# Branch normalization's weights on GpSimd, one silu pass on ScalarE, and rescheduled loads and small stages

**Profiler page.** One profiled execution on the slowest core, in us unless ns is written; L12 is line 12 of the kernel. 1 busy time (PEld: TensorE's weight loads), 2 busy tenths in 40 slices (PEclk: granted clock), 3 DMA queues, 4 the chain that ended last, 5 costly groups with the idle time before them and its releaser, 6 DMA issues.

```text
span 1324.1 us, 19498 instructions; the slowest of 8 cores (1312.9 to 1324.1 us)
## 1 busy us (share of the span) xinstructions
PE 1024.3 (77%) x5788; PEld 532.3 (40%) x5788; DVE 751.9 (57%) x1131; ACT 597.9 (45%) x1139; POOL 276.0 (21%) x299
## 2 busy tenths in 40 slices
PE   0596987898766767677566695887797799999994
PEld 0353544554333434334334342443343344444441
DVE  6445877593664755663245663376333655555576
ACT  2232322455666575677666534255555111111454
POOL 1014634534114101310122100284300000000000
PEclk9997999899888887798867887898898899999997
DMA  9969966755233223142637760600322373221121
GB/s 163 232 165 113 121 126 89 102 118 126 69 71 76 61 65 81 29 83 71 115 78 126 142 147 11 212 1 1 96 39 57 64 141 66 49 48 17 64 80 80
DMA packets 58260, 119.02 MB, mean 90 GB/s; under 512 B 28464, under 2 KB 38448, under 8 KB 54064
## 3 DMA queue, kind: packets, MB, share of 16 engines
q0 software_dynamic: 8496, 47.39, 23.0%
q1 hardware_dynamic: 49664, 70.39, 22.1%
HBM read 133.29 MB, written 31.85 MB: 125 GB/s over the span
## 4 chain that ended last, share of the span: by engine, by line
PE 41%; DVE 20%; ACT 15%; issue 13%; DMA 8%; DVEq 1%; another core or an unknown queue 1%; ACTq 0%; SPq 0%; POOL 0%; POOLq 0%
PE ps L1117 13%; PE ps L804 7%; PE ps L1088 4%; DMA xres<-xin 3%; ACT junk L1138 3%; PE ps L973 3%; PE ps L848 3%; PE ps L859 3%; ACT L1138 2%; PE ps L877 2%; DVE resid L1493 2%; DMA yn<-ybN 2%; ACT Y L1199 2%; DVE vs L1943 1%; DVE yv L1485 1%
## 5 line engine op out<-in xcount | busy, mean ns | idle before, releaser
L1117 PE MATMUL ps<-yaT,wslot 128*128 128x512 bf16 x768 | 169.0, 380 | 0.0
L804 PE MATMUL ps<-hT,wslot 128*128 128x512 bf16 x576 | 137.2, 400 | 31.3 <-DMA wslot<-wglu 11.5
L1138 ACT ACTIVATE tuA<-ps 128x512 f32<-128x512 f32 x96 | 57.3, 597 | 185.6 <-PE ps L1117 143.1
L859 PE MATMUL ps<-rawpad,diagA 128*128 128x256 bf16 (+1 forms) x256 | 62.8, 401 | 67.1 <-ACT xaT L1138 36.4
L1117 PEld LDWEIGHTS ps<-yaT,wslot 128*128 128x128 bf16 x768 | 74.7, 98 | 87.8 <-issue 1.4
L848 PE MATMUL ps<-hT,wslot 128*128 128x512 bf16 x384 | 97.0, 410 | 14.4 <-DVE state L1485 7.3
L1138 ACT ACT_TABLE_LOAD x54 | 69.3, 1283 | 76.6 <-PE ps L1117 18.1
L804 PEld LDWEIGHTS ps<-hT,wslot 128*128 128x128 bf16 x576 | 58.0, 102 | 108.4 <-issue 49.9
L1088 PE MATMUL ps<-wslot,yaT 128*128 128x512 bf16 x384 | 89.2, 394 | 14.8 <-ACT yaT L1138 7.7
L407 POOL TENSOR_TENSOR wts<-m16h,wtab 128x640 bf16<-128x640 bf16 x64 | 83.5, 1335 | 66.5 <-DMA xs<-xres 57.5
L1485 DVE TENSOR_TENSOR Lf<-Lf,Lb 128x512 f32<-128x512 f32 x48 | 34.2, 713 | 96.2 <-ACT Lb L1138 96.2
(11 more groups left out here) (239 smaller groups left out, 2020.3 us busy)
## 6 DMA issues: line engine op xcount, KB each, us to landing
wslot<-ada POOLq DMA_DIRECT2D x8, 1024.0 KB, 11.9
wslot<-wug POOLq DMA_DIRECT2D x16, 512.0 KB, 5.1
Y<-Yc SPq DMA_DIRECT2D x8, 784.0 KB, 9.0
Y<-Y SPq DMA_DIRECT2D x8, 784.0 KB, 7.4
xres<-xin SPq DMA_DIRECT2D x12, 512.0 KB, 44.9
wslot<-wglu POOLq DMA_DIRECT2D x8, 768.0 KB, 17.2
yout<-resid SPq DMA_DIRECT2D x12, 512.0 KB, 2.6
xs<-xres SPq DMA_DIRECT2D x8, 512.0 KB, 10.0
```

What stands on the lines that cost most here:

```text
L804: i = e.matmul(p, w[:, k, j * 128:(j + 1) * 128], hT[:, k, tb * 512:(tb + 1) * 512], start=(k == 0), stop=(k == 7))
L859: i = e.matmul(p[:, 0:n], diagA[jt % 2][:, k, :], rawpad[jt % 2][:, base + k:base + k + n], start=(k == 0), stop=(k == 3))
L1117: i = e.matmul(p, w[:, k, j * 128:(j + 1) * 128], yaT[k // 2][:, k % 2, tb * 512:(tb + 1) * 512], start=(k == 0), stop=(k == 7))
L1138: return e.activation(out, in_, fn, **kw).then_inc(*M.up(sem, done))
```

**Starting point.**

| | before |
|---|---|
| measured, median of 3 | 1317.58 us |
| profiled execution | 1325.6 us, span of its slowest core 1324.1 us |
| TensorE matmuls busy | 1024.3 us, 77% |
| VectorE busy | 751.9 us, 57% |
| ScalarE busy | 597.9 us, 45%, of it 54 table loads 69.3 us |
| GpSimd busy | 276.0 us, 21% |
| chain that ended last, by engine | TensorE 41%, VectorE 20%, ScalarE 15%, issue 13%, DMA 8% |
| square of a whole branch tile on ScalarE, 128x1568 float32 | 1510 ns |
| VectorE's scaling of such a tile | 1786 ns |
| on that chain, near the end | transfer of lnb, 4.84 us at 1224.84 us |

**Task.**

```python
def conformer_conv_mixer(pb, p):          # layer 0, branch B
    val, glu_gate, gate = jnp.split(pb, 3, axis=-1)
    u = val * jax.nn.sigmoid(glu_gate)
    u = depthwise_conv(u, p["b_conv_w"], p["b_conv_b"], 15, 15)
    u = jax.nn.silu(layer_norm(u, p["b_ln_g"], p["b_ln_b"]))
    return u * jax.nn.silu(gate)

def even_layer(x, cond, h0f, h0b, p):     # layer 0
    shift, scale, gate = adaln(cond, p["ada_w"], p["ada_b"])
    proj = (x * (1 + scale) + shift) @ p["w_in"]
    ya, hf, hb = ssd_mixer(proj[..., :A_IN], h0f, h0b, p)
    yb = conformer_conv_mixer(proj[..., A_IN:], p)
    y = jnp.concatenate([ya, yb], axis=-1) @ p["w_out"]
    return layer_norm(ALPHA * x + gate * y, p["ln_g"], p["ln_b"]), hf, hb

def chunk_gmlp_mixer(pc, p):              # layer 1
    u, v, gate = jnp.split(pc, 3, axis=-1)
    v = layer_norm(v, p["c_ln_g"], p["c_ln_b"])
    s = jnp.einsum("gij,bcjgd->bcigd", p["c_ws"], chunks(v)) + p["c_bs"]
    return u * s * jax.nn.silu(gate)      # then gate * (.. @ w_out), residual, layer norm
```

**Modification.**

- Branch normalization: VectorE scales and shifts tile ct two steps ahead of its silu (it was one), GpSimd multiplies the whole 128 x 1568 tile by its weights and adds its biases in the step between, and ScalarE does one silu over the tile. The steps of the silus are moved.
- The reordering of the branch's result (`in_order`) moves from ScalarE to VectorE.
- The GLU weights get a third buffer; tile 2's block is loaded behind the table of convolution weights.
- ybT1 is loaded with ybT0, before the residual tiles.
- In layer 1's v stage, ScalarE does the copy of a tile before the squares of the tile before it. The gate matmuls of layer 1 come ahead of the last v tiles, and the K matmuls and sums come in the second and third of the four v blocks.
- The last layer norm's weights are loaded after ("gated", 15, 0) and waited for after the first residual.
- Some buffers get other lifetimes, and the placement of buffers another seed.

```diff
@@ buffers and loads
-    We = [kt(A.buf("We%d" % i, 8 * 512, BF16, 9, 10)) for i in range(2)]
+    We = [kt(A.buf("We%d" % i, 8 * 512, BF16, 8, 10)) for i in range(2)]
+    wg = A.buf("wg", 8 * 384, BF16, 0, 1)
-        loads["glu", ct] = (block(wflat[ct % 2], 384), wglu_d[ct])
+        loads["glu", ct] = (block((wflat + [wg])[ct % 3], 384), wglu_d[ct])
-            loads["ada", L, blk] = (block(wflat[blk - 4], 512), ada_d[L][blk])
+            loads["ada", L, blk] = (We[blk - 4] if L else block(wflat[blk - 4], 512), ada_d[L][blk])
-    NORMS = (1, 3, 6, 10, 13, 15, 18, 22)
+    NORMS = (2, 4, 7, 10, 14, 16, 19, 22)
@@ GpSimd
+        def branch_affine(ct):
+            y, blks = Y[ct % 2], slice(ct * 8, ct * 8 + 8)
+            e.wait_ge(*M.at(("bnorm", ct)))
+            tt(y, y, P("blngq", blks.start, blks.stop).unsqueeze(2).broadcast_to([128, 8, NPOS]), ALU.mult, ("bweight", ct), "bln_pool")
+            e.wait_ge(*M.at(("bweight", ct)))
+            tt(y, y, P("blnbq", blks.start, blks.stop).unsqueeze(2).broadcast_to([128, 8, NPOS]), ALU.add, ("baffine", ct), "bln_pool")
...
+        load(("glu", 2), "wg")
...
+        e.wait_ge(*M.at(("tr", 2, 7)))
         toeplitz(0, 0)
-        load(("glu", 2), "w0", ("w used", ("glu", 0)))
-        load(("glu", 3), "w1", ("w used", ("glu", 1)))
+        load(("glu", 3), "w0", ("w used", ("glu", 0)))
+        load(("glu", 4), "w1", ("w used", ("glu", 1)))
...
+            if n + 1 in NORMS:
+                branch_affine(NORMS.index(n + 1))
...
+            if i == 7:
+                load(("ada", 1, 4), "we0", ("out", 0, NT - 1, 1))
+                load(("ada", 1, 5), "we1")
-        load(("ada", 1, 4), "w0", ("w used", ("v", 2)))
-        load(("ada", 1, 5), "w1", ("w used", ("v", 3)))
@@ transfers on SyncE
         load_branch(0)
+        load_branch(1)
         for i in range(4):
             load_resid(i)
         e.wait_ge(*M.at(("yaT", 23)))
-        load_branch(1)
...
-        e.wait_ge(*M.at(("gated", 15, 2)))
+        e.wait_ge(*M.at(("gated", 15, 0)))
         for j, n in enumerate(("lng1", "lnb1")):
@@ TensorE
+        ada(1, 4)
+        ada(1, 5)
         tr1(5)
...
+            if vb == 1:
+                e.wait_ge(*M.at("wsT"))
+                for gq in range(4):
+                    p, _ = open_bank(("K", gq), ("Kt", gq))
+                    for j in range(4):
+                        i = e.matmul(p[:, j * 128:(j + 1) * 128], cb16["ones"], wsTb[:, gq * 4 + j, :], start=True, stop=True)
+                    i.then_inc(*M.up("K_mm", ("K", gq)))
-        e.wait_ge(*M.at("wsT"))
-        for gq in range(4):
-            p, _ = open_bank(("K", gq), ("Kt", gq))
-            for j in range(4):
-                i = e.matmul(p[:, j * 128:(j + 1) * 128], cb16["ones"], wsTb[:, gq * 4 + j, :], start=True, stop=True)
-            i.then_inc(*M.up("K_mm", ("K", gq)))
-        ada(1, 4)
-        ada(1, 5)
@@ ScalarE
         def branch_silu(ct):
-            e.wait_ge(*M.at(("bnorm", ct)))
-            for b in range(8):
-                blk = ct * 8 + b
-                c = Y[ct % 2][:, b, :]
-                i = e.activation(c, c, AF.Silu, bias=P("blnbq", blk, blk + 1), scale=P("blngq", blk, blk + 1))
-            i.then_inc(*M.up("bln_act", ("bsilu", ct)))
+            e.wait_ge(*M.at(("baffine", ct)))
+            act(Y[ct % 2], Y[ct % 2], AF.Silu, ("bsilu", ct), "bln_act")
-            if 25 <= n < 33:
-                in_order(n - 25)
...
         for i in range(10):
-            v_tile(0, i, before)
-            before = (0, i)
+            v_tile(0, i)
+            if i:
+                v_squares(0, i - 1, before)
+                before = (0, i - 1)
@@ VectorE
+            if 25 <= n < 33:
+                in_order(n - 25)
-            if n + 1 in NORMS:
-                branch_norm(NORMS.index(n + 1))
+            if n + 2 in NORMS:
+                branch_norm(NORMS.index(n + 2))
...
+                if vb == 2 and i < 4:
+                    spatial_sums(i)
-        e.wait_ge(*M.at("bsB"))
-        for gq in range(4):
-            e.wait_ge(*M.at(("K", gq)))
...
-        for blk in (4, 5):
-            gates(1, blk)
-
-        e.wait_ge(*M.at(("gate", 1, 5, 1)))
...
         e.wait_ge(*M.at(("gated", 15, 2)))
-        e.wait_ge(*M.at(("lnB", 1)))
         for c in range(NT + 1):
             if c < NT:
                 residual(1, c, c)
             if c:
+                if c == 1:
+                    e.wait_ge(*M.at(("lnB", 1)))
```

More of the change, by code:

```diff
@@ L26 @@
 NWT = 16
-LUCK = 14
+LUCK = 19
 ROFF = [2, 261, 520]
@@ L212, in emit @@
     V = A.buf("V", NT * 2048, BF16, 8, 10).rearrange("p (c g d) -> p c g d", c=NT, g=16)
-    We = [kt(A.buf("We%d" % i, 8 * 512, BF16, 9, 10)) for i in range(2)]
-    Kt = A.buf("Kt", 2048, F32, 8, 9).rearrange("p (g i) -> p g i", g=16)
-    bsB = A.buf("bsB", 2048, F32, 8, 8)
-    wsTb = A.buf("wsTb", 2048, BF16, 8, 9).rearrange("p (g i) -> p g i", g=16)
+    We = [kt(A.buf("We%d" % i, 8 * 512, BF16, 8, 10)) for i in range(2)]
+    bsB = A.buf("bsB", 2048, F32, 7, 9)
+    Kt = bsB.rearrange("p (g i) -> p g i", g=16)
+    wsTb = A.buf("wsTb", 2048, BF16, 7, 9).rearrange("p (g i) -> p g i", g=16)
     ugT = A.buf("ugT", NTOK, F32, 9, 9)
@@ L226, in emit @@
     Wo = [[kt(A.buf("Wo%d%d" % (h, nh), 8 * 512, BF16, 5, 7)) for nh in range(2)] for h in range(2)]
-    ybT = {tb: kt(A.buf("ybT%d" % tb, 8 * 512, BF16, 6 if tb == 0 else 7, 7)) for tb in range(3)}
+    ybT = {tb: kt(A.buf("ybT%d" % tb, 8 * 512, BF16, 6 if tb < 2 else 7, 7)) for tb in range(3)}
     ybP = wflat[1][:, 2048:2048 + 8 * NPOS].rearrange("p (q m) -> p q m", q=8)
@@ L233, in emit @@
     bcl = [[A.buf("bcl%d_%d" % (k, r), 128, BF16, 6, 8) for r in range(2)] for k in range(8)]
-    adabg = {0: tmpb[0], 1: A.buf("adabg1", D, F32, 8, 8)}
+    adabg = {0: tmpb[0], 1: A.buf("adabg1", D, F32, 7, 8)}
     wx = A.buf("wx", 8 * 512, BF16, 4.2, 4.2)
@@ L246, in emit @@
     Dshort = A.buf("Dshort", 2 * 32, F32, 0, 4.2).rearrange("p (s d h) -> p s d h", s=2, d=2)
-    normw = [A.buf("normw%d" % q, 256, F32, 4, 6) for q in range(2)]
+    normw = [A.buf("normw%d" % q, 256, F32, 4, (5, 6)[q]) for q in range(2)]
     NEGM = {d: A.buf("NEGM" + d, 128, BF16, 0, 6) for d in "fb"}
[L250 to L256, removed]
+    x_tok = [ct3(A.buf("x_tok%d" % q, NT * 256, BF16, (1.5, 4)[q], (4.2, 6)[q])) for q in range(2)]
+    BT = [A.buf("BT%d" % q, NTOK, BF16, (1.5, 4)[q], (4.2, 6)[q]) for q in range(2)]
+    CT = [A.buf("CT%d" % q, NTOK, BF16, (1.5, 4)[q], (4.2, 6)[q]) for q in range(2)]
+    B_tok = ct3(A.buf("B_tok", NT * 128, BF16, 1.5, 5))
+    rawpad = [A.buf("rawpad%d" % q, RL + 3, BF16, 1.5, 4.2) for q in range(2)]
+    diagA = [A.buf("diagA%d" % q, 4 * 128, BF16, 1.5, 4.2).rearrange("p (k c) -> p k c", k=4) for q in range(2)]
+    xaT = [A.buf("xaT%d" % q, NTOK, BF16, 1.5, 4.2) for q in range(2)]
     HINL = ct3(A.buf("HINL", 8 * 512, BF16, 3, 6), 8)
-    HINS = [[A.buf("HINS%d%d" % (q, s), 512, BF16, 3, 6) for s in range(2)] for q in range(2)]
+    HINS = [[A.buf("HINS%d%d" % (q, s), 512, BF16, (3, 4)[q], (4.2, 6)[q]) for s in range(2)] for q in range(2)]
     zs = ct3(A.buf("zs", 4 * 512, F32, 3, 6), 4)
@@ L275, in emit @@
     junk = A.buf("junk", D, BF16, 6, 10)
[L277 to L283, removed]
-    acS = A.buf("acS", NTOK, BF16, 0, 2)
-    nlf = A.buf("nlf", 512, F32, 0, 1)
@@ L286, in emit @@
[L286 to L292, removed]
@@ L293, in emit @@
-    wtab = A.buf("wtab", 64 * 40, BF16, 0, 1)
-    m16h = A.buf("m16h", 128, BF16, 0, 1)
-    wts = [A.buf("wts%d" % q, 640, BF16, 1, 1).rearrange("p (s a c) -> p s a c", s=5, a=8) for q in range(NWT)]
+    wg = A.buf("wg", 8 * 384, BF16, 0, 1)
+    dtw = kt(A.buf("dtw", 8 * 32, BF16, 0, 1.5))
+    dtall = ct3(A.buf("dtall", NT * 32, F32, 0, 1.5))
+    dtA = ct3(A.buf("dtA", NT * 32, F32, 0, 1.5))
+    lndt = ct3(A.buf("lndt", NT * 32, F32, 0, 1.5))
+    dt3 = A.buf("dt3", 4 * 192, F32, 0, 1.5).rearrange("p (c v s h) -> p c v s h", c=4, v=2, s=3)
@@ new lines, in emit @@
+    lnd3 = A.buf("lnd3", 4 * 96, F32, 0, 1.5).rearrange("p (c s h) -> p c s h", c=4, s=3)
+    acS = A.buf("acS", NTOK, BF16, 0, 2)
+    nlf = A.buf("nlf", 512, F32, 0, 1.5)
+    rem = [A.buf("rem%d" % v, 512, F32, 0, 1.5) for v in range(2)]
+    midb = [A.buf("midb%d" % v, 512, BF16, 0, 1.5) for v in range(2)]
+    tsA = [A.buf("tsA%d" % q, 512, F32, 0, 1.5) for q in range(2)]
+    ub = [A.buf("ub%d" % q, 8 * XW, BF16, 0, 1.5).rearrange("p (q m) -> p q m", q=8) for q in range(2)]
+    sgp = [A.buf("sgp%d" % q, 8 * NPOS, BF16, 0, 1.5).rearrange("p (q m) -> p q m", q=8) for q in range(2)]
@@ L296, in emit @@
+    Xb = [A.buf("Xb%d" % q, 8 * XW, BF16, 1, 1.5).rearrange("p (b m) -> p b m", b=8) for q in range(3)]
+    wtab = A.buf("wtab", 64 * 40, BF16, 0, 1.5)
+    m16h = A.buf("m16h", 128, BF16, 0, 1.5)
+    wts = [A.buf("wts%d" % q, 640, BF16, 1, 1.5).rearrange("p (s a c) -> p s a c", s=5, a=8) for q in range(NWT)]
```

(111 more changed lines are left out.)

**Outcome.** Run time went down by 4.0%.

The changed kernel takes 1265.34 us (median of 4 runs, 1263.22 to 1268.98); the kernel before, timed beside it, 1317.95 us. The ratio is 0.9603, 95% interval 0.9572 to 0.9634, so it is about 52 us faster. The profiled execution took 1263.55 us, with a span of 1261.9 us. The forecast was 1283 us, range 1265 to 1303. In some executions of every kernel a part of the cores is granted a lower clock and the time is longer: medians here leave them out, and as the kernel before shows this mildly beside the last two experiments (1327.5 us, with about half its cores at a clock of 0.88 instead of 0.90, where it took 1319.88 us beside the first four), all six are compared with the 1319.88 us.

A forecast was written before the change was run, and what follows sets the result against it. TensorE, busy 77% of the span, was taken to bound the kernel through its gaps. Gains of 8 + 10 + 5 + 14 + 3 = 40 us, less 5, gave 35: 1317.6 - 35 = 1283 us, range 1265 to 1303.

The forecast's parts named there:

- the largest term: End of layer 1's v stage: ScalarE keeps up with TensorE, u group 0 fills the gap; 14 us gained.
- GpSimd's passes lie off the path: Scan: GpSimd's 16 passes, 3.9 us each and 62 us in all, run a step ahead of the silus.
- the moved gate matmuls land in a stretch that is already busy: Layer 1's v stage: about 7 us of gate matmuls move to where TensorE is busy 66.3 of 68 us.
- The scan: ScalarE loses at least 34 us of work; of TensorE's 36.4 us wait for xaT only part returns: 10 us.
- its strongest way to the slow side: Scan: GpSimd's 7.8 us pairs slow VectorE and delay GpSimd's products, eight tiles at about 5 us; ends near 1325 us.
- The reordering: Scan: VectorE takes over ScalarE's reordering, 17.3 us in its larger group, within the 10 us counted for the scan.
- GLU weights: GLU stage: a third block loaded early removes TensorE's 11.5 us wait but competes with x; 8 us gained.
- ybT: ybT1 comes earlier; of TensorE's 9.3 us wait, 5 us gained.
- The last layer norm's weights: Before the last residuals: of a 4.84 us wait for lnb in the chain, 3 us gained.
- The deduction of 5 us: Taken off the 40 us sum of gains for the tighter branch pipeline and VectorE's extra reordering.
- a tighter branch pipeline: Branch normalization: its norm follows the reload by a step less; shares the 5 us deduction with VectorE's extra reordering.

The follow-up runs named there:

- the last two experiments: The changed kernel without GpSimd's weight and bias passes, 1248.49 us; the changed kernel with only the reordering back on ScalarE, 1281.23 us.
- the first four: The changed kernel with parts undone: layer 1's part, ratio 0.9805; only ScalarE's v-stage order, 0.9739; silus and reordering, 0.9697; only the silus, 0.9605.

**Why the prediction was right, and where it was short.**

The forecast was faster, to 1283 us; it came to 1265.34. The gain was 52 us where 35 were forecast. The direction held, and so did the mechanism of the largest term; two statements did not: that GpSimd's passes lie off the path, and that the moved gate matmuls land in a stretch that is already busy. The time lies 0.3 us inside the range of 1265 to 1303, and that it lies inside at all is luck.

The main cause of the outcome is the end of layer 1's v stage. With the v stage's order on ScalarE and the place of the K matmuls and gates undone, and all else as changed, the kernel took 1293 to 1295 us, 27 us more than changed and half of the gain. In the kernel before, ScalarE copied a tile, waited 0.9 us for VectorE's sum, and squared the same tile, 2.06 us a tile; TensorE makes a tile in 1.73 us where nothing holds it. So ScalarE was 12 us behind when the last v matmul ended, and TensorE met K matmuls, gates and a wait of 9.2 us for the sums Kt before the first u matmul. The timeline before shows one tile on ScalarE and VectorE (start us, us, engine):

```profile
1008.39 0.59 ACT L1138 ACTIVATE V<-ps 128x512 bf16<-128x512 f32 x1
...
1009.08 0.69 DVE L1943 TENSOR_REDUCE vs<-ps 128x1 f32<-128x512 f32 x1 [1.37 <-ACT V L1138]
1009.87 0.60 ACT L1138 ACTIVATE tuA<-ps 128x512 f32<-128x512 f32 x1 [0.89 <-DVE vs L1943]
1010.36 0.19 ACT L1138 ACTIVATION_READ_ACCUMULATOR tuA<-ps 128x1 f32 x1
1010.46 0.59 ACT L1138 ACTIVATE V<-ps 128x512 bf16<-128x512 f32 x1
```

The timeline after shows the square of the tile before run straight behind the copy, and ScalarE waiting for TensorE:

```profile
970.74 0.60 ACT L1162 ACTIVATE V<-ps 128x512 bf16<-128x512 f32 x1 [0.55 <-PE ps L1111]
971.23 0.59 ACT L1162 ACTIVATE tuA<-ps 128x512 f32<-128x512 f32 x1
971.43 0.69 DVE L1987 TENSOR_REDUCE vs<-ps 128x1 f32<-128x512 f32 x1 [1.03 <-ACT V L1162]
971.71 0.20 ACT L1162 ACTIVATION_READ_ACCUMULATOR tuA<-ps 128x1 f32 x1
972.46 0.60 ACT L1162 ACTIVATE V<-ps 128x512 bf16<-128x512 f32 x1 [0.55 <-PE ps L1111]
```

Three of TensorE's waits in these stages before (total us, times, longest):

```profile
PE ps L746 <- DVE Kt L1493: 9.2, 1, 9.2
PE ps L1088 <- ACT yaT L1138: 7.7, 1, 7.7
PE ps L1107 <- ACT tuA L1138: 5.2, 4, 1.7
```

After, the first and the third have gone from the list, and the second reads:

```profile
PE ps L1111 <- ACT yaT L1162: 1.5, 1, 1.5
```

Point by point:

- The end of the v stage was put at 14 us and measured 27. That ScalarE's lag opens the gap was right; the term was mis-sized. It named 16 us of idle time and the low clock (0.74 in the gap; over the v stage 0.88 before and 0.97 after) and still counted less than the idle time alone. TensorE was idle for 35.4 us of the v and u stages before and for 16.1 after, some of it matmul records that the trace lacks. With ScalarE's order alone undone the kernel was 18 us slower, so the order is the larger part.
- The rest of that term is where the moved matmuls land. The prediction had the gates' 7 us of matmuls land in the stretch in which TensorE is busy 66.3 of 68 us. They stand earlier, at 897 us of the trace after, ahead of the last transposes. At that place, between 905 and 942 us of the trace before, TensorE was busy 22.5 of 36.8 us and waited 7.7 us for copies (yaT). That wait is 1.5 us after, 2.1 with only ScalarE's order undone, and 7.2 with the gates back at the end. The placement was not undone alone; by difference it gives some 9 us by time.
- The scan was put at 10 us and is 19 us shorter in the trace (472.8 to 453.8; the median of the eight cores says the same). Undoing both the silus and the reordering cost 12 us by time and 13.5 in the scan; the 5.5 us left belong to what else changed in it and were not isolated. The silus' moved steps are a candidate: the kernel before makes 58 table loads on ScalarE (54, and 4 at the silus' own line), 1.28 us each, the changed kernel 50, and so does each of the runs that undo or leave out parts of the scan's change.
- The statement that GpSimd's passes lie off the path was a wrong step. With the passes left out (weights and biases missing) the kernel took 1248.5 us, 17 to 19 us less than changed, and the slowest core's scan 433.5 us instead of 453.8. With the silus back in eight parts on ScalarE and no passes it took the same time as the changed kernel (1265.15 us). So ScalarE's single pass is worth 17 to 20 us, and GpSimd's passes cost as much. The part that names this change is worth nothing on balance.
- The prediction named as its strongest way to the slow side that GpSimd slows VectorE and delays its own products, and priced it at eight times 5 us. Measured, the cost is real at about half that, 17 to 20 us, and was paid back by ScalarE's relief. How VectorE is slowed stands in the timeline after:

```profile
377.38 6.01 POOL L410 TENSOR_TENSOR Y<-Y,pp_sb 128x1568 f32<-128x1568 f32 x2 [18.66 <-DVE Y L1501]
377.76 2.98 DVE L1501 TENSOR_TENSOR Lf<-Lf,Lb 128x512 f32<-128x512 f32 x1
380.66 0.41 DVE L1501 TENSOR_TENSOR yv<-ps,toff 128x256 f32<-128x256 f32 x1
380.99 0.67 DVE L1501 TENSOR_TENSOR MT<-Lf,ps 128x512 bf16<-128x512 f32 x1
381.58 2.09 DVE L1501 TENSOR_TENSOR yv<-yv,toff 128x256 f32<-128x256 f32 x1
```

  and, with the passes left out:

```profile
380.23 0.68 DVE L1499 TENSOR_TENSOR Lf<-Lf,Lb 128x512 f32<-128x512 f32 x1
380.82 0.41 DVE L1499 TENSOR_TENSOR yv<-ps,toff 128x256 f32<-128x256 f32 x1
381.16 0.67 DVE L1499 TENSOR_TENSOR MT<-Lf,ps 128x512 bf16<-128x512 f32 x1
381.75 0.41 DVE L1499 TENSOR_TENSOR yv<-yv,toff 128x256 f32<-128x256 f32 x1
```

  Lf plus Lb, otherwise 0.69 us, takes 2.98 and ends just behind GpSimd's first pass; yv plus toff, otherwise 0.42, takes 2.09 and ends just behind the second, whereas the two operations between them, each with one operand in PSUM (`ps`), run at their usual 0.41 and 0.67 us. The Trainium skill, "SBUF — State Buffer", section "Who interferes with whom", states that a VectorE instruction with two SBUF inputs contends with a GpSimd instruction that reads SBUF, and that the port they contend for is an exclusive lock. This trace agrees, with 2.98 against 0.69 us. A pair of passes holds VectorE for up to 4 us, and VectorE's busy time in the scan is 22 us longer with the passes than without. TensorE's waits for VectorE there (for x_tok and fins) are 52 us with them and 37 without; no wait of TensorE or VectorE for a GpSimd product shows in the trace after.
- The reordering: the prediction counted only the larger of its two groups on ScalarE, 17.3 us; with the other, 9.1 us, it was 26.4. It costs VectorE 2.0 us a tile (two copies of 392 ns, two of 621) where it cost ScalarE 3.4 (three of about 1130). Put back on ScalarE alone it cost 14 us by time and 15.5 in the scan (median of the cores), and on top of the eight-part silus 12 us by time. So it makes most of the scan's gain, and is larger than the 10 us counted for the whole term.
- GLU weights: 8 us forecast, 3.7 us by the width of the stage. The wait is gone, but a wait for x with its positions grew from 2.6 to 8.2 us. The prediction had named the competition of the early load with x; that this is what lengthens the wait was not tried.
- ybT: 5 us forecast; the first output stage is 7.7 us shorter and its 9.3 us wait gone. Not isolated by a run.
- The last layer norm's weights: 3 us forecast, 1.2 us by the tail's width. VectorE's wait of 5.7 us for them is gone, but in its place VectorE waits 5.2 us for the matmuls of the last projection.
- The deduction of 5 us had two reasons. For a tighter branch pipeline nothing was found: no engine's wait for the reload of a branch tile shows in the scan. VectorE's extra reordering is real, 16 us busy and 11.3 us waiting for the store of the tile before, but the move gained more than it cost.

From 35 us forecast, the terms of 14 and 10 us that came to 27 and 19 add 22, the deduction 5, and ybT 3; GLU and tail take off 6. That is 59 us by the widths of two profiled executions; the first GLU matmul came 3.8 us earlier, for no cause that was looked for, which makes the 62 us between the two spans. The profiled execution of before stood 8 us above its median; the timed runs say 52.

**What to carry to other kernels.**

When an engine reads one result twice and another engine's read stands between, let it take the second read of the tile before right after the first read of this one; here ScalarE's pace went from 2.06 us to TensorE's 1.73 us a tile and the kernel gained 18 us by it. Put matmuls whose inputs are long ready where TensorE waits: 7 us of gate matmuls cut a wait of 7.7 us to 1.5. Before work is moved to an idle GpSimd, look at VectorE's operations around it that take both inputs from SBUF: here such an operation ended only behind the pass it ran beside, and 48 us of GpSimd time cost 17 to 20 us of the run, about what they freed on ScalarE.

**What the runs showed of the hardware.**

- GpSimd's multiply or add of a 128 x 1568 float32 tile with weights repeated over 196 columns took 3.01 us, 1.9 ns a column, where its multiply of 128 x 1024 by a full second operand took 2.34 us at the median, 2.3 ns a column; the 3.9 us forecast from the latter's mean, 2.55 us, was too high.
- The bfloat16 reordering of 512 columns with a stride took 1.13 us on ScalarE and 0.62 us on VectorE, while a ScalarE copy of 512 columns from PSUM into the same type without it took 0.59 us.
- TensorE's granted clock was 0.74 in the half-idle gap before the u groups (busy 14.9 of 31 us) of the kernel before and 0.68 (13.0 of 28 us) with layer 1's part undone, and 1.00 and 0.99 in the busy stretches right behind it.
